# Latent attention: the scores of step u+2 are issued ahead of the transposes of step u

## The diff under test

In each step TensorE issues the six score matmuls of step u+2 ahead of the eight transposes of step u. The wait for the exponentials of step u, which stood in `transposes`, is made ahead of the scores as well, since these overwrite the score buffer that the exponentials of step u read. In the last two steps of the last pair there are no scores to issue. The programs of the other engines are as they were.

```diff
             def turn(i, first=False, last=False):
                 for u in range(NQ):
-                    transposes(i, u, last)
                     si, su = next_step(i, u + 2)
                     if not (last and u + 2 >= NQ):
+                        pe.wait_ge(p_ready, i * NQ + u + 1)
                         scores(si, su, number(i, T // 2 - 1, 2, last) if su == T else
                                number(i, max(NEXT_COLUMNS), 2, last) if su == 0 else None)
+                    transposes(i, u, last)
                     if u in OWN_COLUMNS:
                         pe.wait_ge(lo_ready, number(i, u, 2, last) - 2)
                         columns(bank(u, 2, last), i, 1, OWN_COLUMNS[u])
```

## What the kernel has to compute

```python
q = (rms_norm(c_q, g_cq) @ w_uq).reshape(B, S, B_HEADS, B_NOPE_DIM + B_ROPE_DIM)
kv = (rms_norm(c_kv, g_ckv) @ w_ukv).reshape(B, S, B_HEADS, B_NOPE_DIM + B_V_DIM)
qn, qr = q[..., :B_NOPE_DIM], q[..., B_NOPE_DIM:]
kn, v = kv[..., :B_NOPE_DIM], kv[..., B_NOPE_DIM:]
...
qr = rope(qr, cos[:, :, None], sin[:, :, None])
kr = rope(k_rope, cos, sin)
...
s = (jnp.einsum('bqhd,bkhd->bhqk', qn_i, kn)
     + jnp.einsum('bqhd,bkd->bhqk', qr_i, kr)).astype(jnp.float32) * scale
pr = jax.nn.softmax(s, axis=-1).astype(v.dtype)
return jnp.einsum('bhqk,bkhd->bqhd', pr, v)
```

## The kernel as it stood

| what | value |
|---|---|
| median of three runs | 1153.78 us (1149.15 to 1156.48) |
| the profiled execution | 1149.14 us, span 1147.4 us |
| mean granted TensorE clock | 0.971 |
| TensorE matmuls busy | 1044.1 us (91%) |
| VectorE busy | 750.0 us (65%) |
| ScalarE busy | 716.2 us (62%) |
| steps of latent attention | about 265 to 526 us of the span |

### Profiler output for the unedited kernel

One profiled execution on the slowest core, in us unless ns is written; L12 is line 12 of the kernel. 1 busy time (PEld: TensorE's weight loads), 2 busy tenths in 40 slices (PEclk: granted clock), 3 DMA queues, 4 the chain that ended last, 5 costly groups with the idle time before them and its releaser, 6 DMA issues. The chain is left out here.

```text
span 1147.4 us, 16411 instructions
## 1 busy us (share of the span) xinstructions
PE 1044.1 (91%) x5660; PEld 879.2 (77%) x5660; DVE 750.0 (65%) x1217; ACT 716.2 (62%) x1269; POOL 239.2 (21%) x579
## 2 busy tenths in 40 slices
PE   7999998667999999997999947899999999997996
PEld 5888886465888878786788835778888888876885
DVE  5366556446677777783845468368988989872454
ACT  6576656346777777773733235367787877873665
POOL 3643342221211212100000036021212212120000
PEclk9999999779999999999999969999999999999999
DMA  8300100010000000001987248369999999976222
GB/s 283 111 25 32 33 11 10 19 51 2 1 1 20 1 0 18 1 19 50 356 293 257 92 165 287 131 255 378 404 388 390 400 385 406 386 220 222 74 74 92
DMA packets 49132, 181.91 MB, mean 159 GB/s; under 512 B 6870, under 2 KB 17145, under 8 KB 36770
## 3 DMA queue, kind: packets, MB, share of 16 engines
q1 hardware_dynamic: 41648, 159.86, 36.5%
q0 software_dynamic: 4752, 16.78, 5.8%
q10 hardware_dynamic: 2658, 4.31, 1.0%
HBM read 151.56 MB, written 31.47 MB: 160 GB/s over the span
## 5 line engine op out<-in xcount | busy, mean ns | idle before, releaser
L2463 DVE TENSOR_TENSOR ex_w_lo<-ex_raw,ex_w_hi 128x2048 fp32r<-128x2048 f32 x91 | 203.1, 2286 | 21.9 <-ACT ex_w_hi L2389 21.9
L2389 ACT ACTIVATE ex_w_hi<-ex_raw 128x2048 fp32r<-128x2048 f32 x91 | 169.2, 1911 | 10.8 <-PE ex_gp L2324 7.2
L1492 DVE TENSOR_TENSOR la_pt_lo<-la_turned,la_pt_hi 128x512 fp32r<-128x512 f32 x128 | 82.4, 685 | 25.0 <-ACT la_pt_hi L1333 24.4
L1333 ACT ACTIVATE la_pt_hi<-la_turned 128x512 fp32r<-128x512 f32 x128 | 70.8, 595 | 42.0 <-PE la_turned L1212 41.0
L1325 ACT ACTIVATE la_probs<-la_score,la_nm 128x1024 f32<-128x1024 f32 x64 | 71.7, 1120 | 14.0 <-DVE la_nm L1486 13.9
L1484 DVE TENSOR_REDUCE la_mx<-la_score 128x1 f32<-128x1024 f32 x64 | 77.7, 1215 | 3.3 <-PE la_score L1203 3.3
L1212 PE MATMUL la_turned<-ident,la_probs 128*128 128x128 f32 x512 | 69.6, 275 | 8.0 <-ACT la_probs L1325 4.0
L1212 PEld LDWEIGHTS la_turned<-ident,la_probs 128*128 128x128 f32 x512 | 58.3, 141 | 20.2 <-DVE la_qk_lo L1479 6.5
L573 PE MATMUL mx_prod<-mx_w_hi,mx_xT_hi 128*128 128x512 f32 (+2 forms) x192 | 69.9, 364 | 3.9 <-DVE mx_w_lo L905 3.9
L2286 POOL DMA_INDIRECT x_acc<-ex_o,tokens x15 | 44.8, 2989 | 135.5 <-ACT ex_o L2409 135.5
L574 PE MATMUL mx_prod<-mx_w_lo,mx_xT_hi 128*128 128x512 f32 (+2 forms) x192 | 66.1, 344 | 0.0
(11 more groups left out here) (349 smaller groups left out, 2942.9 us busy)
## 6 DMA issues: line engine op xcount, KB each, us to landing
ex_raw<-in_w_e_gate_dram SPq DMA_DIRECT2D x32, 1024.0 KB, 13.2
ex_raw<-in_w_e_up_dram SPq DMA_DIRECT2D x32, 1024.0 KB, 14.6
ex_raw<-in_w_e_down_dram SPq DMA_DIRECT2D x32, 1024.0 KB, 12.1
mx_rows<-in_x_dram SPq DMA_DIRECT2D x8, 512.0 KB, 3.8
op_rows<-y SPq DMA_DIRECT2D x8, 512.0 KB, 4.5
ex_raw<-in_w_out_dram SPq DMA_DIRECT2D x16, 256.0 KB, 6.3
op_res<-in_x_dram SPq DMA_DIRECT2D x8, 512.0 KB, 9.0
x_acc<-op_xo SPq DMA_DIRECT2D x8, 512.0 KB, 6.2
```

The source lines that it names most:

```text
L1333: act.activation(pt_hi[:, g % 2, 4 * b:4 * b + 4, j * P:(j + 1) * P], bank(u, b, last)[:, :].rearrange("p (k q) -> p k q", k=4), ACT.Copy) ...
L1492: dve.tensor_tensor(here(pt_lo), bank(u, b, last)[:, :].rearrange("p (k q) -> p k q", k=4), view32(here(pt_hi)), ALU.subtract).then_inc(lo ...
L2389: act.activation(w_hi[:, u, :], slots.raw(u, e), ACT.Copy).then_inc(hi_ready[u], 1)
L2463: dve.tensor_tensor(w_lo[:, u, :], slots.raw(u, e), view32(w_hi[:, u, :]), ALU.subtract).then_inc(lo_ready[u], 1)
```

## Measured

Slower: a run takes 4.4% more time than it did.

| what | before | changed |
|---|---|---|
| median | 1153.8 us (1149.15 to 1156.48) | 1204.32 us (1201.37 to 1206.71) |
| ratio to before, 95% interval | | 1.0437 (1.0414 to 1.046) |
| span of the profiled execution | 1147.4 us | 1202.7 us |
| TensorE matmuls busy | 1044.1 us (91%) | 1063.2 us (88%) |
| mean granted TensorE clock | 0.971 | 0.962 |

A forecast was written before the change was run, and what follows sets the result against it. The prediction took a 4.6 us ring over TensorE and ScalarE, longer in steps with columns, as the bound instead of TensorE's 4.0 us step. The steps summed to 315 us against 256; plus 59, taken as 54, gave 1208 us, range 1188 to 1224.

The forecast's parts named there:

- That TensorE would stop being the bound: Stage from about 265 to 526 us: TensorE, busy 256.0 of 271.0 us before, would wait on a ring longer than its step.
- That ScalarE's program order closes the ring: ScalarE must split step u before making the exponentials of u+1, so the scores no longer hide the ring.
- The length of the ring, 4.6 us in the sum: Every changed step: scores 1.46 us plus the old ring of 3.1 us, with a little for semaphores, gives 4.6 us.
- The slack that hid it, 3.1 us in a step of 4.0: Before the change: ring 0.74 + 1.08 + 1.25 = 3.1 us, below the 4.0 us step, hidden behind scores and values.
- The steps with columns, 5.0 us, and 6.0 with a projected tile: 28 of 64 steps, waiting for VectorE's first low split: 5.0 us each, about 6.0 for the nine projecting a tile.
- the sum of 59 us: Loss over 64 steps: 36 x 4.6 + 19 x 5.0 + 9 x 6.0 = 315 us against 256, plus 59.
- cut to 54: Loss finally taken for the whole kernel: plus 54 us, between plus 59 and plus 38 (4.6 us everywhere).
- The way to the other side: Scores first cover transpose waits, maxima come earlier; ring hidden, the stage's idle 10 us goes: 1144 us; no separate chance.

## Looking back

### Why the prediction was right

The kernel lost 50.5 us (1204.32 against 1153.8) because the six score matmuls, 1.48 us, now stand ahead of the transposes, and two chains of waits that had been hidden behind TensorE's work run through the transposes.

The first is a ring, and it runs through every step: scores, transposes, ScalarE's high splits, ScalarE's exponentials of the next step, and the next scores. The changed kernel's plain steps (no columns of queries and keys to transpose, no tile to project) repeat every 4.36 us, where they took 3.27, and TensorE waits 0.90 us at the end of each. The 33 steps without columns grew by 19.8 + 6.3 = 26.1 us. With TensorE's order as changed, but with ScalarE's exponentials and VectorE's maxima moved ahead so that no such ring is closed, plain steps took 3.42 us and the kernel 1180.13 us. With half the score matmuls ahead plain steps took 3.70 us and the kernel 1170.09 us.

The second acts in the 28 steps with columns: the columns need a buffer that VectorE's low split of the transposed probabilities sets free, and this comes later too. Those steps grew by 19.9 us. TensorE's matmuls waited there for 28.1 us, against 2.3 before. The first two steps, at the lower granted clock, grew by 5.6 us, and the last, with no scores ahead of its transposes, shrank by 1.2.

- **That TensorE would stop being the bound.** Right. Its idle time in the stage went from 15.0 to 50.9 us while no engine got more instructions.
- **That ScalarE's program order closes the ring.** Right, for the steps without columns. In the changed kernel ScalarE is idle for 1.68 us ahead of the split with the maximum for its next exponentials already made, and with both moves ahead these steps came back near their times of before, 3.42 and 3.93 us against 3.27 and 4.07. This agrees with the Trainium skill, PSUM — Partial Sum Buffer, section Engine vs sequencer instructions: the queues of ScalarE and VectorE run strictly first in, first out. Moving the exponentials alone, which had been expected to show it, did not: it closed another ring and cost more (1249.3 us). And opening the ring gave back only 24.2 of the 50.5 us, since the steps with columns stayed long.
- **The length of the ring, 4.6 us in the sum.** A little too long; 4.36 us was measured. The scores were 1.48 (1.46 foreseen) and the exponentials to the next TensorE instruction 1.27 (1.25), but transposes to split took 0.64 us, not 0.74, since the weight load from which 0.74 was counted starts before the first transposing matmul; from that matmul it was 0.64 before the change too. Split to exponentials took 0.97, not 1.08, since the exponentials start before the second split has ended in the record. On the 33 steps without columns that is 146.0 us (18 at 4.37, 15 at 4.49) where 4.6 each gives 151.8.
- **The slack that hid it, 3.1 us in a step of 4.0.** Right in kind, but 4.0 is a mean over unlike steps. By the terms just named the ring was 0.64 + 0.97 + 1.27 = 2.88 us before, so a plain step of 3.27 us had 0.39 us of slack and one with a projected tile, of 4.07 us, had 1.19. They grew by 1.10 and 0.42 us. The sum did not suffer, since it took the new lengths less the whole of the old.
- **The steps with columns, 5.0 us, and 6.0 with a projected tile.** Right as means: 4.97 and 6.05. The first is made of unlike steps: three of the first pair, which have no values to multiply yet, took 4.37 us, the fifteen others 4.78 to 5.63. The wait named for them, on VectorE's low split, was 28.1 us over 28 steps. With the columns moved behind the values it was 6.2 us and the kernel took 1191.33 us, 13.0 us less. So this wait is worth up to 13.0 of the 50.5 us; what the move gains in the kernel before was not run.
- **What the sum left out.** The first two steps ran at the lower granted clock; at 4.37 us each, as the next ones, they would have taken 3.8 us less. The sum also gave 4.6 us to each of the last two steps, which have no scores ahead of their transposes; the one that was timed took 3.31. So the sum of 59 us was too high by 8.5. It was cut to 54 with no row behind the cut, and that this came nearer to 50.5 is luck.
- **The way to the other side,** that starting the scores first would cover waits while the ring stayed hidden. It did not come. Scores first do cover the wait of the second transposes for the key columns' low parts (2.9 us of matmul waits before, none on that line after), and ScalarE's waits for the maxima fell from 13.9 to 2.4 us, but the ring did not stay hidden.

Not settled: how the loss of the steps with columns divides between the two chains. Both run through the same steps, so their shares cannot simply be added, and moving the maxima lengthened these steps (6.75 us with both, against 6.05).

### What to carry to other kernels

Before reordering one engine, write down each ring of waits with the other engines in their program order, and compare its length with the bound's work in a step, for each kind of step and not for the mean: an instruction put between a result and the next engine's need of it lengthens the ring in full, and costs nothing only while there is slack. Here the slack was 0.39 us in the plain steps and 1.48 us was put in, so each grew by 1.10. Do the same for the buffers: an instruction that fills a buffer waits for the engine that empties it. When one engine's order is moved to cut a ring, follow the new order through the others too: the exponentials moved ahead alone closed another ring, over ScalarE and VectorE, and cost 86 us (1240.87 against 1155.18) in the kernel with TensorE's old order.

### What the runs showed of the hardware

In the changed kernel the granted TensorE clock was at 0.50 for about 13.6 us at the start of the stage (an estimate from the four windows: 1.8 + 5 + 5 + 1.8). The windows (us, busy us, granted clock behind the POOL count):

```profile
265.00:270.00 5.00, 3.60 (x13) 2.73 (x14) 1.68 (x2) 2.40 (x3) 1.28 (x1) 0.82 0.02 3
270.00:275.00 5.00, 4.72 (x13) 3.19 (x12) 1.77 (x4) 1.21 (x2) 0.00 (x0) 0.50 0.00 0
275.00:280.00 5.00, 4.31 (x15) 3.15 (x14) 2.65 (x4) 2.84 (x5) 0.00 (x0) 0.50 0.00 0
280.00:285.00 5.00, 3.81 (x18) 2.85 (x17) 2.30 (x5) 2.66 (x5) 0.00 (x0) 0.82 0.00 2
```

0.50 is the level of 1.2 GHz, 1.00 that of 2.4; 0.82 is the mean of a window with both. At the low level the same group of eight transposes took longer:

```profile
274.51 1.91 PE L1212 MATMUL la_turned<-ident,la_probs 128*128 128x128 f32 x8
```

1.91 us against 1.04 at the full clock. Ahead of the fall TensorE had waited 1.81 us and then 1.40 us, for its matmuls at 264.98 and 267.00 us; its score matmuls start 0.23 us apart up to 268.0 us and 0.43 us apart behind it.

The fall is not of the swap alone: in the kernel before, the clock was 0.66 from 265 to 270 us, behind the same wait of 1.40 us, and full from 270 on. What differs is how long it lasted. With half of the scores ahead, or the first pair in the old order, it was full from 270 or 275 us. With the exponentials and the maxima moved, or the columns behind the values, it was 0.50 from 270 to 280 as in the changed kernel; with the exponentials alone moved and the swap, 0.80 from 270 to 275; with TensorE's old order, 0.50 from 270 to 275 and again from 285 to 290. Each of these is one profile, and no run separates the swap from the waits that come with it. The Trainium skill, TensorE: Matmul & The Clock Gate, section What's actually happening, says that a gate passes either half of the clock's pulses or all of them, by how busy the engine was of late; the two levels agree with the rows.
